# The last pair's scatter in two parts, the first inside the second columns' down products

**Trace summary.** One profiled execution on the slowest core, in us unless ns is written; L12 is line 12 of the kernel. 1 busy time (PEld: TensorE's weight loads), 2 busy tenths in 40 slices (PEclk: granted clock), 3 DMA queues, 4 the chain that ended last, 5 costly groups with the idle time before them and its releaser, 6 DMA issues.

```text
span 857.8 us, 13351 instructions
## 1 busy us (share of the span) xinstructions
PE 818.7 (95%) x5760; PEld 511.7 (60%) x5760; DVE 284.1 (33%) x587; ACT 176.4 (21%) x308; POOL 38.0 (4%) x67
## 2 busy tenths in 40 slices
PE   4999999899999999999999999999899999999997
PEld 3777777787643555345436888788654554455534
DVE  2155533513731212111113844581542121121213
ACT  4056013511411101111013111300411111110111
POOL 4100000020200000000000000000120000000000
PEclk8999999999999999999999999999899999999999
DMA  9999866685699999999999969457489999999991
GB/s 342 370 316 368 303 231 236 238 308 200 219 390 424 420 425 424 421 426 424 427 415 386 381 213 334 148 180 310 162 332 422 424 424 421 424 422 425 425 418 61
DMA packets 69221, 292.54 MB, mean 341 GB/s; under 512 B 4017, under 2 KB 6182, under 8 KB 48628
## 3 DMA queue, kind: packets, MB, share of 16 engines
q1 hardware_dynamic: 67156, 289.70, 85.6%
q10 hardware_dynamic: 1248, 1.08, 0.5%
q0 software_dynamic: 768, 1.04, 0.4%
HBM read 290.10 MB, written 1.70 MB: 340 GB/s over the span
## 4 chain that ended last, share of the span: by engine, by line
PE 86%; DVE 8%; DMA 4%; ACT 1%; issue 1%; SPq 0%; DVEq 0%
PE ps L1955 25%; PE ps L1983 12%; PE ps L2093 6%; PE ps L1931 6%; PE ps L1535 5%; PE ps L1998 4%; PE ps L1599 4%; PE ps L1721 3%; PE ps L1807 3%; PE ps L1593 3%; PE ps L1574 3%; DMA ring<-in_moe_w_up 3%; PE ps L2089 1%; DVE xT L1205 1%; DVE hs L1175 1%
## 5 line engine op out<-in xcount | busy, mean ns | idle before, releaser
L1955 PE MATMUL ps<-ring,arena 128*64 128x512 f32 x832 | 223.6, 593 | 3.4 <-DMA ring<-in_moe_w_up 1.8
L1955 PEld LDWEIGHTS ps<-ring,arena 128*64 128x64 f32 x832 | 72.3, 137 | 111.1 <-issue 107.9
L1983 PE MATMUL ps<-ring,arena 128*64 128x512 f32 x512 | 113.4, 595 | 1.1 <-ACT arena L856 1.1
L1983 PEld LDWEIGHTS ps<-ring,arena 128*64 128x64 f32 x512 | 36.2, 137 | 66.4 <-issue 63.1
L1326 DVE SCALAR_TENSOR_TENSOR arena<-ps,arena 128x256 f32<-128x256 f32 x32 | 20.0, 666 | 153.1 <-PE ps L1955 153.1
L2093 PE MATMUL ps<-hs,ring 128*128 128x256 f32 x320 | 70.3, 380 | 0.0
L2093 PEld LDWEIGHTS ps<-hs,ring 128*128 128x128 f32 x320 | 60.5, 190 | 9.3 <-issue 1.4
L1931 PE MATMUL ps<-arena 128*128 (+1 forms) x512 | 60.0, 275 | 0.0
L1931 PEld LDWEIGHTS ps<-arena 128*128 128x128 f32 x512 | 58.4, 192 | 0.4 <-issue 0.4
L1955 PE MATMUL ps<-hs,arena 128*64 128x512 f32 x128 | 56.3, 593 | 0.0
L1535 PE MATMUL ps<-ring,csil 128*32 128x128 f32 x1536 | 50.9, 290 | 4.1 <-DVE arena L967 4.1
(11 more groups left out here) (312 smaller groups left out, 873.7 us busy)
## 6 DMA issues: line engine op xcount, KB each, us to landing
ring<-in_moe_w_up SPq DMA_DIRECT2D x64, 1024.0 KB, 15.8
ring<-in_moe_w_down SPq DMA_DIRECT2D x64, 1024.0 KB, 13.1
ring<-in_mod_w SPq DMA_DIRECT2D x24, 2048.0 KB, 12.9
ring<-in_moe_w_gate SPq DMA_DIRECT2D x20, 2048.0 KB, 13.2
hs<-in_moe_w_gate SPq DMA_DIRECT2D x8, 2048.0 KB, 15.2
ring<-in_hy_in_w SPq DMA_DIRECT2D x6, 2048.0 KB, 14.3
ring<-in_ab_in_w SPq DMA_DIRECT2D x4, 2048.0 KB, 12.7
arena<-in_moe_w_gate SPq DMA_DIRECT2D x4, 2048.0 KB, 15.0
```

The lines of the kernel that those rows point to most:

```text
L1955: ins = mm(bank(4 + w)[e * 64:e * 64 + 64, :], xg[:, k, e * 64:e * 64 + 64], weights[:, k, :], start=(k == 0), stop=(k == KD - 1))
L1983: ins = mm(bank(6 + half)[e * 64:e * 64 + 64, :], hidT[:, f, e * 64:e * 64 + 64], down_unit(n + 4 + e)[:, f, half * 512:half * 512 + 512], ...
```

**Timings so far.**

- median of 3 runs: 860.23 us (857.46 to 862.83)
- profiled execution, its own time: 860.25 us
- its span in the profile: 857.8 us
- granted TensorE clock, mean: 0.988
- TensorE matmul busy: 818.7 us (95%)
- VectorE busy: 284.1 us (33%)
- ScalarE busy: 176.4 us (21%)
- moved by DMA: 292.54 MB, mean 341 GB/s

**Computes.**

```python
def moe(h, router_w, router_b, w_gate, w_up, w_down):
    ...
    a = jnp.einsum('td,edf->etf', t, w_gate)
    b = jnp.einsum('td,edf->etf', t, w_up)
    hid = jax.nn.silu(a) * b * gates.T[:, :, None].astype(t.dtype)
    out = jnp.einsum('etf,efd->td', hid, w_down)
    return out.reshape(bn, L, d)
...
        for l in range(DEPTH):
...
            x = x + g1 * out
            h = _rms(x, norm_g[l, 1]) * (1.0 + sc2) + sh2
            x = x + g2 * moe(h, router_w, router_b, moe_w_gate[l], moe_w_up[l], moe_w_down[l])
```

**Patch.** The down products of the last pair get a function of their own. It does the first columns for all four row blocks of the hidden values, then the second columns for the first two blocks, then the scatter of chunks 0 to 3, then the second columns for the last two blocks, and then the scatter of chunks 4 to 7. VectorE adds parts 0 and 1 before it copies the second columns and parts 2 and 3 after it. ScalarE's program is the same.

```diff
                 hidden(NPAIR - 1)
-                take_last()
                 if l == 0:
                     v.tensor_copy(hraw[:, :, NS * T:NS * T + NS], modT[:, 1, 0:8, :])
-                residual(l, 5, [0, 1, 2, 3])
+                residual(l, 5, [0, 1, 2, 3], parts=(0, 1))
+                take_last()
+                residual(l, 5, [0, 1, 2, 3], parts=(2, 3))
...
-                def down(i, last=False):
+                def last_down():
+
+                    i = NPAIR - 1
+                    pe.wait_ge(q["a_hT"], i + (n0 + 1))
+                    pe.wait_ge(q["d_hT"], i + (n0 + 1))
+                    pe.wait_ge(q["down_low_in"], (i + (n0 + 1)) * 32)
+
+                    def rows_of_columns(half, fs):
+                        for f in fs:
+                            for e in range(2):
+                                ins = mm(bank(6 + half)[e * 64:e * 64 + 64, :], hidT[:, f, e * 64:e * 64 + 64],
+                                         down_unit(n + 4 + e)[:, f, half * 512:half * 512 + 512],
+                                         start=(f == 0), stop=(f == KF - 1))
+                                if half and f == KF - 1:
+                                    used(ins, n + 4 + e)
+                        return ins
+
+                    def scatter_chunks(ks):
+                        for k in ks:
+                            ins = mm(bank(0, 4)[:, k * 256:k * 256 + 256], y[:, k * 128:k * 128 + 128], ST7,
+                                     start=False, stop=False, skip_group_check=True)
+                            if k % 2:
+                                ins.then_inc(q["m_add"], 1)
+
+                    rows_of_columns(0, (0, 1))
+                    for e in range(2):
+                        arrived(pe, n + 4 + e, i)
+                    rows_of_columns(0, (2, 3)).then_inc(q["m_half"], 1)
+                    rows_of_columns(1, (0, 1)).then_inc(q["down_low_free"], 1)
+                    pe.wait_ge(q["a_y"], y0 + 4 * NPAIR - 3)
+                    scatter_chunks(range(0, 4))
+                    rows_of_columns(1, (2, 3))
+                    pe.wait_ge(q["d_y"], y0 + 4 * NPAIR - 3)
+                    scatter_chunks(range(4, KD))
+
+                def down(i):
...
-                            if last and 2 in fs and half == 0:
-                                ins.then_inc(q["m_half"], 1)
...
-                def last_scatter():
-                    pe.wait_ge(q["a_y"], y0 + 4 * NPAIR - 3)
-                    for k in range(KD):
-                        if k in (2, 4, 6):
-                            ins.then_inc(q["m_add"], 1)
-                        if k == 4:
-                            pe.wait_ge(q["d_y"], y0 + 4 * NPAIR - 3)
-                        ins = mm(bank(0, 4)[:, k * 256:k * 256 + 256], y[:, k * 128:k * 128 + 128], ST7,
-                                 start=False, stop=False, skip_group_check=True)
-                    ins.then_inc(q["m_add"], 1)
...
-                down(NPAIR - 1, last=True)
-                last_scatter()
+                last_down()
```

**Outcome.** The kernel needs nearly the same time, 0.35% more.

The changed kernel takes 863.29 us (median of 14 runs, 861.28 to 866.25), the kernel before 860.17 us in the runs beside it (857.46 to 863.18, 14 runs). The ratio is 1.0035, with a 95% interval of 1.0024 to 1.0046: slower by 3.1 us, between 2.1 and 4.0. The profiled execution took 864.27 us with a span of 862.4 us (before 860.25 and 857.8); its mean granted clock is 0.995 (before 0.988).

What follows compares the result with a forecast made beforehand. The prediction took TensorE to bound the changed stretch, with no transfer waited for. It summed 860.23 + 0.63 (layer 0) + about 0.75 (layer 1) = 861.6 us, range 858.8 to 864.0.

Steps and rivals of the forecast that it cites:

- Direction and main mechanism: Last pair's down products: the second columns' copy, no longer hidden behind the scatter, makes TensorE wait about 0.87 us; 861.6 us forecast.
- the additions end 0.63 us later: Layer 0, VectorE: additions of chunks 4 to 7 end at 465.06 instead of 464.43; layer 1 gives 0.63 to 0.88 us.
- the delay that is passed on is that of the additions: Behind both layers' scatter: next products or final transposes wait for the last additions, passing on 0.63 and about 0.75 us.
- The rival in the prediction, later loads of the next stage: Last down buffers, freed 1.87 us later, push back next-stage loads until TensorE waits; about 869 us, slower by over 1%: 0.03.

**Why the prediction was right in sign and too small in size.**

**Direction and main mechanism: right.** The forecast was a loss of about 1.4 us, to 861.6, inside 858.8 to 864.0; measured were 863.29 us against 860.17, ratio 1.0035 (1.0024 to 1.0046). The reason given was that the copy of the second columns, hidden behind the scatter of chunks 0 to 3 before, would stand alone between the last down products and chunks 4 to 7. The trace shows TensorE idle there for 0.82 us in each layer, against 0.87 forecast. With the new column order kept but all chunks scattered behind the down products, this wait was gone, and the kernel took 859.28 us beside 860.43 before. So the placement of the first scatter ahead of the last down products is the main cause of the loss: it saves no matmul, it only takes from the copy the work that covered it. That the time still fell inside the range is in part luck: in the profiled pair 2.65 of 4.45 us came from a term that the sum did not have, as told below, and some executions lie above 864.0, the profiled one (864.27 us) among them.

**The term "the additions end 0.63 us later": mis-sized.** It measured 0.90 us in each layer, 13.31 instead of 12.41 us from the start of the down products to the end of the additions. The sum took the last eight rows of the down products at about 1.76 us and the four chunks at 1.86; interleaved they took 1.94 (459.35 to 461.29) and 1.92 (457.43 to 459.35), 0.24 us more in all. These pieces stand where the changed order alternates between two kinds of matmul, so the alternation is the likely reason; no kernel was made to show it, and the ends of matmuls are modelled. With the skipped overflow block taken out of both kernels, the changed one's stretch from the start of the last down products to the step behind the norm (layer 0) or to the last output transfer (layer 1) was longer by 0.90 us in each layer, which confirms the size.

**The step "the delay that is passed on is that of the additions": failed.** The prediction let the next stage start when the data was there. It left out that TensorE must also get its program behind the experts, where it jumps over a block of code for overflowing experts that these inputs skip. At the end of layer 1 this jump begins 0.07 us behind VectorE's copy of the second columns and lasts 3.30 to 3.68 us in all five traces of kernels that keep the block. Inside it a load of code begins 1.00 to 1.05 us behind the copy, and the output transposes begin 1.50 to 1.56 us behind the load's end and 0.06 us behind the jump's. The copy is what the last semaphore wait in TensorE's program ahead of the block looks at. The change put that copy 4.25 us later by the clock of the span (851.94 against 847.69), of which 2.15 were there at the start of layer 1's last down products and 2.10 came in layer 1 itself, while the end of the additions moved only 0.90 there. Before, the jump ran under the scatter and the additions, and only 0.51 us of idle time was left of it; after, TensorE stood for 1.67 us, and layer 1's stretch grew by 2.40 us instead of 0.90: 2.10 from the later copy, and 0.29 because the jump took 3.59 us instead of 3.30. The 0.29 is no more than the jump varies between traces: with the change in layer 0 alone it took 3.62 us in the unchanged layer 1.

In layer 0 the jump itself took 0.45 us before and 0.75 after, and delayed nothing. There a gap of 0.53 us opened later, in the middle of the norm's matmuls, and the stretch grew by 2.05 us. A load of code ended at 467.33, and the matmuls went on 1.65 us behind it; with the change in layer 0 alone they went on 1.47 us behind a load's end. Without the skipped block both layers' gaps vanished: the changed kernel took 859.40 us and the kernel before 858.12, a difference of 1.3 us by the medians and 1.80 by the stretches, instead of 3.1 and 4.45.

The Trainium skill says in "Runtime: NRT & Kernel Launch", section "Instruction fetch mechanics", that an engine's code comes in blocks of 16 KiB by a DMA queue of its own, and that a taken branch to a block that is not at hand must wait for a load. The traces agree: on queue q8, 39 packets of kind instruction carry 0.64 MB, 16.4 KB each (on q14 ten more carry 8 KB each), and the transposes wait for such a load only in the kernels that jump over the block. The section also calls the cost of crossing a block's boundary mostly hidden; in layer 0 that fits the kernel before, whose norm runs without a gap, and not the changed one, where 0.53 us stood open.

**Sum.** By the stretches: 2 × 0.90 for the order, and 1.15 in layer 0 and 1.50 in layer 1 for code loads, 4.45 us in the one profiled pair. The medians give 3.1 us (2.1 to 4.0), so the pair overstates the typical cost. The changed kernel's profiled execution was a long one: its span of 862.4 us lies 1.4 us above the median of its 14 spans (861.0), while that of the kernel before, 857.8, lies 0.4 below its median in later runs (858.2, 25 executions). The kernel before was profiled with the shortest jump seen at the end, 3.30 us against up to 3.68, and with layer 0 alone changed the gap in the norm was 0.2 us shorter; whether these make up the difference was not settled.

**The rival in the prediction, later loads of the next stage, did not come about.** The transfer that waits for a down buffer of layer 0 was issued at 461.31 instead of 459.11 us, but from the step behind the norm of layer 0 to the last down products of layer 1 both kernels need 370.30 us.

What stays open is why layer 0's load comes where it does. In the changed kernel and in the one with layer 0 alone changed it starts 0.91 to 0.92 us behind the start of VectorE's scaling of chunks 4 to 7 (466.27 and 466.60). In the kernel before a load ran from 463.84 to 464.89, when ScalarE's scaling of chunks 0 to 3 had just ended, and the norm began 1.92 us behind its end, without a gap. That the code's position against its blocks decides this is likely, and no kernel was made to show it.

**What to carry to other kernels.**

When work is moved up into a stretch, ask what the moved work was covering. Here the scatter covered a copy of 0.69 us, and moving it up left the copy bare. Look also for the last semaphore wait ahead of a jump in each engine's program: at the end of this kernel the jump, and the load of code inside it, started only after that wait, so a later wait cost more than the data that it delayed. The length of the jump's own record shows this at once, and an idle time of kind issue behind it (0.51 us in the kernel before) can be the sign that little of its cover is left.

**What the runs showed of the hardware that was not expected.**

At the end of layer 1, where the jump waits for code, a load took 0.89 to 1.24 us of one DMA engine, and TensorE's first matmul behind it came 1.50 to 1.56 us after its end. From the end of the copy that the last wait looks at to that first matmul it was 3.43 to 3.81 us in five traces. The same jump in layer 0 took 0.45 to 0.77 us. The profile put TensorE's idle time of 1.67 us down to VectorE's additions, since these ended shortly before. That it was not these additions is shown by the changed kernel without the skipped block, where the first transposes ran while the last additions were still going on (849.81, against an end at 851.31).

Taking the skipped block out of the kernel before made it 2.3 us faster (858.12 us against 860.43, ratio 0.9973, 0.9958 to 0.9987), though the block never runs. The stretch at the end of layer 1 explains 0.25 us of this and that in layer 0 nothing; where the rest lies was not looked for.
